# A transformer kernel's opening: x first, modulation weights in pairs, six progressive first chunks

## The diff under test

- `w_ada` is loaded a pair at a time (tile k of scale and tile k of shift, 1 MB), with one chunk of the stream behind each pair; x comes ahead of them, in two halves with a semaphore each. The two loads of gate weights (2 MB each) move from the opening to after the fourth chunk is done, ahead of chunk 8 in the queue. Constants are split, and most come later.
- The squares of x have four buffers in place of two, and 24 matmuls on a cleared tile run ahead of the statistics.
- GpSimd multiplies the eight tiles of x by the reciprocal root; ScalarE then applies gain and shift per tile (its scale and bias operands), and makes the high part; VectorE keeps the low part. VectorE makes both dots of tile k right before gain and shift of k. The list of shift dots for GpSimd is empty, so all sixteen are on VectorE.
- Six chunks in place of three are taken progressively: each step (k, d) is three matmuls, in the order of `FIRST_STEPS`. The first four chunks get buffers of their own, so the first six can be in place together. ScalarE's loop over the chunks now converts chunks from 6 on.
- The copies for masks and tables go behind the opening on VectorE, and the two sines behind it on ScalarE.

```diff
 ADA = 24
-ADA_GROUPS = ((8, 4), (12, 4), (0, 2), (2, 2), (4, 2), (6, 2), (16, 4), (20, 4))
+ADA_GATES = ((16, 4), (20, 4))
+FIRST = 6
+FIRST_STEPS = ([(0, 0), (0, 1), (1, 0), (1, 1), (0, 2), (1, 2)] + [(2, d) for d in range(3)] + [(k, 3) for k in range(3)]
+               + [(3, d) for d in range(4)] + [(k, 4) for k in range(4)] + [(4, d) for d in range(5)] + [(k, 5) for k in range(5)]
+               + [(k, d) for k in range(5, 8) for d in range(6)])
...
 
-        KEPT_AT = {"p2": (16, 24, 64, 72, 80, 32, 40, 88), "p6": ("w0", "w1", 64, 72, 0, 32, 40, 8),
...
         POSI = at("POSI", OFF_T + 11 * 2 * KB, [P, SEQ], I32)
-        SQ = at("SQ", OFF_U + 16 * KB, [P, 2, SEQ])
+        SQ = at("SQ", OFF_U + 16 * KB, [P, 4, SEQ])
...
+        PHASE_OF = {d: ("p1", d) for d in range(4)}
         for phase, d0 in (("p2", D_P2), ("d1", D_D1 + 16), ("p6", D_P6), ("d2", D_D2 + 16), ("pg", D_PG)):
...
                 sp.dma_start(RAW[:, slot, :], a["stream"][source]).then_inc(raw_here[slot], 16)
 
-            def load_ada(n):
-                m, many = ADA_GROUPS[n]
+            def load_pair(k):
+                sp.dma_start(WADA[:, k:k + KT + 1:KT, :],
+                             a["w_ada"][0:2 * DM].rearrange("(s m p) k -> m p s k", s=2, p=P)[k]).then_inc(pair_here[k], 16)
+
+            def load_gates(n):
+                m, many = ADA_GATES[n]
                 sp.dma_start(WADA[:, m:m + many, :],
-                             a["w_ada"][m * P:(m + many) * P].rearrange("(m p) k -> p m k", p=P)).then_inc(ada_here[n], 16)
+                             a["w_ada"][m * P:(m + many) * P].rearrange("(m p) k -> p m k", p=P)).then_inc(pair_here[n], 16)
 
             sp.dma_start(CROW[:, :], a["c"].partition_broadcast(P)).then_inc(c_here, 16)
-            sp.dma_start(VECS[:, :], a["vecs"]).then_inc(vecs_here, 16)
             for k in range(2):
                 sp.dma_start(X[:, 4 * k:4 * k + 4, :],
-                             a["x"][4 * k * P:(4 * k + 4) * P].rearrange("(k p) n -> p k n", p=P)).then_inc(x_here, 16)
-            load_ada(0)
-            load(0, 0)
-            load_ada(1)
-            load(1, 1)
-            load(2, 2)
-            for n in range(2, 6):
-                load_ada(n)
-            load(3, 3)
-            for n in range(6, 8):
-                load_ada(n)
-            for d in range(SLOTS, N_DENSE):
+                             a["x"][4 * k * P:(4 * k + 4) * P].rearrange("(k p) n -> p k n", p=P)).then_inc((x_here, x_rest)[k], 16)
+            for n in range(4):
+                load_pair(n)
+                load(n, n)
+            load_pair(4)
+            sp.wait_ge(w_lo, 1)
+            load(4, 0)
+            load_pair(5)
+            sp.wait_ge(w_lo, 2)
+            load(5, 1)
+            load_pair(6)
+            load_pair(7)
+            for d in range(6, N_DENSE):
+                if d == 8:
+                    sp.wait_ge(mm, 4)
+                    for n in range(2):
+                        load_gates(n)
                 if d - SLOTS in PHASE_OF:
                     sp.wait_ge(w_lo, d - SLOTS + 1)
                 else:
...
+            wait(pool, E["x_rstd"], 2)
+            for k in range(KT):
+                E["x_scaled"].mark(nc.gpsimd.tensor_tensor(X[:, k, :], X[:, k, :], T[6][:, :], ALU.mult))
+            for m in POOL_SHIFTS:
+                pool.wait_ge(pair_here[m], 16)
+                E["x_scaled"].mark(nc.gpsimd.tensor_tensor(WADA[:, m, :], WADA[:, m, :], CROW[:, :], ALU.mult))
             fetch(VEC2[:, :], a["vec2"], tabs_here)
             fetch(PE2[:, :, :], a["pe2"], tabs_here)
             fetch(CMASK[:, :, :, :], a["cmask"], tabs_here)
-            wait(pool, E["ada_dot"], 16)
+            wait(pool, E["u_t"], KT)
...
-                wait(act, E["x_stats"], k - 1)
-                return E["x_sq"].mark(f(SQ[:, k % 2, :], src, ACT.Square))
+                wait(act, E["x_stats"], k - 3)
+                return E["x_sq"].mark(f(SQ[:, k % 4, :], src, ACT.Square))
 
             def rms(bank, tile):
 
                 wait(act, E["x_stats"], KT)
                 table_set(EXP_LN_SET)
-                E["x_ln"].mark(f(tile[:, :], bank[:, :], ACT.Ln, scale=1.0 / DM, bias=EPS))
-                wait(act, E["x_ln"], 1)
+                E["x_rstd"].mark(f(tile[:, :], bank[:, :], ACT.Ln, scale=1.0 / DM, bias=EPS))
+                wait(act, E["x_rstd"], 1)
                 E["x_rstd"].mark(f(tile[:, :], tile[:, :], ACT.Exp, scale=-0.5))
 
-            for dst, src, here in ((POSI[:, :], a["positions"].partition_broadcast(P), pos_here),
+            for dst, src, here in ((VECS[:, :], a["vecs"], vecs_here),
+                                   (ONES, a["const"][:, 2, :], vecs_here),
                                    (COLS[:, :], a["cols"], pos_here),
-                                   (CONST[:, :, :], a["const"], const_here),
-                                   (T[0][:, 0:4 * P], a["tri_mask"], const_here)):
+                                   (POSI[:, :], a["positions"].partition_broadcast(P), pos_here)):
                 act.dma_start(dst, src).then_inc(here, 16)
             act.wait_ge(c_here, 16)
             E["silu_c"].mark(f(CROW[:, :], CROW[:, :], ACT.Silu))
-            act.wait_ge(x_here, 32)
             for k in range(KT):
+                act.wait_ge(x_here if k < 4 else x_rest, 16)
                 squares(X[:, k, :], k)
             rms(B[5], T[6])
+            hi_of_weights(0)
+
+            def u_full(k):
+
+                if k in POOL_SHIFTS:
+                    wait(act, E["x_scaled"], KT + POOL_SHIFTS.index(k) + 1)
+                    E["ada_dot"].mark(f(WADA[:, k, :], WADA[:, k, :], ACT.Copy, accum_out=DOTS[:, k:k + 1]))
+                wait(act, E["x_scaled"], k + 1)
+                wait(act, E["gain_cols"], k + 1)
+                E["u_t"].mark(f(X[:, k, :], X[:, k, :], ACT.Identity, scale=GS[:, k:k + 1], bias=MOD[:, k:k + 1]))
+
+            def u_high(k):
+
+                wait(act, E["u_t"], k + 1)
+                E["u_hi"].mark(f(UH[:, k, :], X[:, k, :], ACT.Copy))
+
+            for k in range(KT):
+                u_full(k)
+                u_high(k)
+                if k < 5:
+                    hi_of_weights(k + 1)
+                if k == 3:
+                    for dst, src in ((CONST[:, 0:2, :], a["const"][:, 0:2, :]), (CONST[:, 3:5, :], a["const"][:, 3:5, :]),
+                                     (T[0][:, 0:4 * P], a["tri_mask"])):
+                        act.dma_start(dst, src).then_inc(const_here, 16)
+            wait(act, E["angle"], 1)
+            wait(act, E["converted"], 2)
             act.wait_ge(tabs_here, 16 * 3)
-            hi_of_weights(0)
-            wait(act, E["converted"], 1)
-            wait(act, E["angle"], 1)
             E["sines"].mark(f(T[1][:, :], T[8][:, :], ACT.Sin))
             E["sines"].mark(f(T[0][:, :], T[8][:, :], ACT.Sin, scale=0.5))
-            hi_of_weights(1)
-            hi_of_weights(2)
-            for k in range(KT):
-                wait(act, E["u_t"], k + 1)
-                wait(act, E["shift"], k // 2 + 1)
...
-            hi_of_weights(3)
+            wait(act, E["sines"], 2)
 
             for d in range(32):
-                if 4 <= d + 2 < 32:
+                if FIRST <= d + 2 < 32:
                     hi_of_weights(d + 2)
...
+            E["converted"].mark(v.memset(UH[:, KT - 1, :].bitcast(F32), 0.0))
...
-            dve.wait_ge(const_here, 16 * 2)
+
+            def dots(m):
+                E["ada_dot"].mark(stt(WADA[:, m, :], WADA[:, m, :], 1.0, CROW[:, :], ALU.mult, ALU.mult,
+                                      accum_out=DOTS[:, m:m + 1]))
+
+            def modulation(k):
+
+                dve.wait_ge(pair_here[k], 16)
+                dots(KT + k)
+                if k not in POOL_SHIFTS:
+                    dots(k)
+                wait(dve, E["ada_dot"], 2 * k + 2)
+                chain.done(tt(MOD[:, k:k + KT + 1:KT], DOTS[:, k:k + KT + 1:KT], VECS[:, V_BADA + k:V_BADA + k + KT + 1:KT], ALU.add))
+                E["gain_cols"].mark(stt(GS[:, k:k + 1], MOD[:, KT + k:KT + k + 1], 1.0, VECS[:, V_GPRE + k:V_GPRE + k + 1],
+                                        ALU.add, ALU.mult))
+
+            def gate_modulation(first, end):
+                for n, (m, many) in enumerate(ADA_GATES):
+                    if m == first:
+                        dve.wait_ge(pair_here[n], 32)
+                for m in range(first, end):
+                    dots(m)
+                wait(dve, E["ada_dot"], end)
+                chain.done(tt(MOD[:, first:end], DOTS[:, first:end], VECS[:, V_BADA + first:V_BADA + end], ALU.add))
+
+            def u_low(k):
+
+                wait(dve, E["u_hi"], k + 1)
+                E["u_lo"].mark(tt(UL[:, k, :], X[:, k, :], UH[:, k, :], ALU.subtract))
+
+            wait(dve, E["silu_c"], 1)
+            dve.wait_ge(vecs_here, 32)
+            modulation(0)
+            lo_of_weights(0)
+            modulation(1)
+            u_low(0)
```

(116 more changed lines are left out.)

## The program it belongs to

```python
# x: [1, 512, 1024] f32   c: [1, 1024]   w_ada: [1024, 3072]   w_in: [1024, 3864]
mod = jax.nn.silu(c) @ w_ada[l] + b_ada[l]
shift, scale, gate = jnp.split(mod, 3, axis=-1)
h = rmsnorm(x, g_pre[l]) * (1.0 + scale[:, None, :]) + shift[:, None, :]
proj = h @ w_in[l]
...   # retention with rotary positions, sparse attention, gates
y = rmsnorm(mixed @ w_out[l], g_post[l])
x = x + gate[:, None, :].astype(x.dtype) * y
...   # the second block: feed-forward, two attentions, feed-forward, a last gated projection
```

## The kernel as it stood

| what | before |
|---|---|
| median of the timed runs | 1532.15 us (1529.62 to 1534.60) |
| the profiled execution's span | 1528.3 us |
| TensorE busy | 1455.9 us, 95% of the span |
| VectorE busy | 835.5 us, 55% |
| ScalarE busy | 685.4 us, 45% |
| GpSimd busy | 203.5 us, 13% |
| first chunk product starts | 40.40 us |
| TensorE busy from 40.4 to 59.5 us / 59.5 to 67.1 us | 18.14 of 19.10 us / 6.79 of 7.60 us |
| TensorE busy from 72 to 160 us | all of it |
| one low part of u (VectorE) | about 0.7 us |

### Profiler output for the unedited kernel

One profiled execution on the slowest core, in us unless ns is written; L12 is line 12 of the kernel. 1 busy time (PEld: TensorE's weight loads), 2 busy tenths in 40 slices (PEclk: granted clock), 3 DMA queues, 4 the chain that ended last, 5 costly groups with the idle time before them and its releaser, 6 DMA issues.

```text
span 1528.3 us, 21948 instructions
## 1 busy us (share of the span) xinstructions
PE 1455.9 (95%) x8504; PEld 1229.4 (80%) x8504; DVE 835.5 (55%) x1444; ACT 685.4 (45%) x1303; POOL 203.5 (13%) x319
## 2 busy tenths in 40 slices
PE   4899999899999999999999999989999999999997
PEld 2788876678988888888898787769888888888997
DVE  5777736776555444432275576574754444422374
ACT  4554535677542222231263566676432323222463
POOL 0000000443410000000040222451300000000121
PEclk9999999899999999999999999999999999999998
DMA  9633340003123233333414221402033323332321
GB/s 372 234 97 97 120 170 10 1 2 119 48 70 96 96 96 96 96 97 96 127 39 152 70 69 42 149 31 99 13 106 96 99 95 97 98 111 90 118 84 56
DMA packets 41970, 147.23 MB, mean 96 GB/s; under 512 B 4624, under 2 KB 6688, under 8 KB 41504
## 3 DMA queue, kind: packets, MB, share of 16 engines
q1 hardware_dynamic: 38240, 129.55, 26.0%
q0 software_dynamic: 3072, 15.71, 2.7%
q10 hardware_dynamic: 576, 0.85, 0.2%
HBM read 141.91 MB, written 4.19 MB: 96 GB/s over the span
## 4 chain that ended last, share of the span: by engine, by line
PE 83%; DVE 8%; ACT 5%; issue 2%; DMA 1%; POOL 0%; SPq 0%; DVEq 0%; ACTq 0%; POOLq 0%
PE B L279 25%; PE B L280 25%; PE B L281 25%; PE B L1732 2%; PE B L1968 1%; ACT T L608 1%; PE B L1811 1%; DVE AL L1336 1%; DVE WADA L1134 1%; DVE X L1099 1%; PE B L1711 1%; DVE WL L1088 1%; ACT AH L608 1%; DMA X<-in_x 1%; DVE UL L1106 1%
## 5 line engine op out<-in xcount | busy, mean ns | idle before, releaser
L279 PE MATMUL B<-UH,WH 128*128 128x512 f32 (+1 forms) x1120 | 422.2, 377 | 16.5 <-DVE UL L1143 6.4
L280 PE MATMUL B<-UL,WH 128*128 128x512 f32 (+1 forms) x1120 | 417.5, 373 | 0.0
L281 PE MATMUL B<-UH,WL 128*128 128x512 f32 (+1 forms) x1120 | 417.5, 373 | 0.0
L279 PEld LDWEIGHTS B<-UH,WH 128*128 128x128 f32 x1120 | 212.8, 190 | 57.6 <-DVE UL L1106 8.4
L608 ACT ACTIVATE WH<-RAW 128x1024 fp32r<-128x1024 f32 x178 | 186.6, 1052 | 126.6 <-DMA RAW<-in_stream 108.3
L281 PEld LDWEIGHTS B<-UH,WL 128*128 128x128 f32 x1120 | 212.7, 190 | 36.7
L280 PEld LDWEIGHTS B<-UL,WH 128*128 128x128 f32 x1120 | 212.9, 190 | 35.6
L1088 DVE TENSOR_TENSOR WL<-RAW,WH 128x1024 fp32r<-128x1024 f32 x98 | 120.5, 1234 | 155.4 <-ACT WH L608 155.1
L608 ACT ACTIVATE T<-B 128x256 f32<-128x256 f32 (+3 forms) x207 | 96.6, 467 | 131.9 <-PE B L281 80.1
L1413 DVE TENSOR_TENSOR WL<-RAW,WH 128x1024 fp32r<-128x1024 f32 x80 | 98.0, 1226 | 76.7 <-ACT WH L608 74.0
L608 ACT ACTIVATE T<-T 128x512 f32<-128x512 f32 (+3 forms) x131 | 68.7, 525 | 131.9 <-DVE T L1417 119.2
(11 more groups left out here) (338 smaller groups left out, 2865.2 us busy)
## 6 DMA issues: line engine op xcount, KB each, us to landing
RAW<-in_stream SPq DMA_DIRECT2D x202, 512.0 KB, 3.5
WADA<-in_w_ada SPq DMA_DIRECT2D x4, 2048.0 KB, 19.3
RAW<-in_stream SPq DMA_DIRECT2D x16, 384.0 KB, 3.3
WADA<-in_w_ada SPq DMA_DIRECT2D x4, 1024.0 KB, 18.4
W<-in_w POOLq DMA_DIRECT2D x2, 2048.0 KB, 11.0
X<-in_x SPq DMA_DIRECT2D x2, 1024.0 KB, 10.2
DECAY<-in_decay POOLq DMA_DIRECT2D x1, 2048.0 KB, 8.3
X<-in_x POOLq DMA_DIRECT2D x2, 1024.0 KB, 7.5
```

Source lines behind the costliest of these rows:

```text
L279: nc.tensor.matmul(out, lh, rh, start=start, stop=False, **kw)
L280: nc.tensor.matmul(out, lh, rl, start=False, stop=False, **kw)
L281: return nc.tensor.matmul(out, ll, rh, start=False, stop=stop, **kw)
```

## Expected

TensorE was taken to bound the kernel, with VectorE full in the opening and ScalarE's copies delaying chunk 6. Chunk 6 moving from 78 to 72.5 us shortens the kernel equally, giving 1526.7 us, range 1521 to 1532.5.

## Timing with the edit

New time over old: 1.0027, so close to no change.

The changed kernel takes 1534.92 us (median of 20 runs, 1533.06 to 1536.42); the kernel before, in 20 runs beside it, 1529.76 us. The ratio is 1.0027, 95% interval 1.0020 to 1.0034: 0.27% slower, where 1526.7 us and a gain were forecast.

What follows compares the result with a forecast made beforehand.

Steps and rivals of the forecast that it cites:

- the way to the other side: GpSimd's products slow VectorE's dots and pauses keep TensorE's clock low until past 45 us: chunk 6 near 80, kernel 1534 us.
- VectorE's stretch: In the opening, VectorE is full from near 24 us with dots, small operations and low parts: 31 us, last u near 55.
- ScalarE's order: Copies for chunks 0 to 3 (9.6 us) precede chunk 6's conversion: it starts 12.1 us after the first chunk's last step.
- chunk 8 is in time: Chunks 7 and 8 are converted in time, although the gates' 4 MB now go ahead of chunk 8.
- From VectorE to TensorE's late steps: After the last u near 55 us, TensorE owes six chunks' late steps, 0.69 us each; first chunk ends near 59.5 to 60.5.
- The sum: Start of chunk 6 moves from 78 to 72.5 us, gaining 5 to 6 us of some 20 the earlier start seems to offer.

## Afterwards

### Why the prediction was wrong

- **The main cause: GpSimd's products stretched VectorE's work.** The change makes the eight products of x with its reciprocal root on GpSimd, from 20.6 to 35.4 us, while VectorE is the engine that everything waits for. The prediction costed them at 1.8 us each, found that they stay ahead of the dots, and counted nothing for VectorE; it named the contention as the way to the other side, with 1534 us. That is the step that failed: VectorE's stretch was summed as 31 us of undisturbed operations. In the trace seven of VectorE's operations in this stretch are longer by about 1 us each, whatever their own size: a dot takes 2.31 instead of 1.22 us, a sum of 128x2 takes 1.11 instead of 0.16, and the dot right behind the last product takes 1.21 again. With the products cut to 8 columns VectorE's low parts came 8.4 us earlier, of which 7.6 are stretching (the last low part of u ended at 54.5 us instead of 62.9), and the kernel took 1526.57 us instead of 1534.92. With the products on VectorE itself, work added and not removed, it took 1529.18. So 8.35 us of the time (7.6 by the ratios to the kernel before), more than the whole loss of 5.2, is the price of these products on GpSimd.
- **What the durations look like.** VectorE's stretched dots start 2.2 us apart, and the 0.16 us operations 1.1 us apart: each waits about 1.07 us more than it works. Eight such turns of GpSimd (8 x 1.07 = 8.6) and VectorE's own operations between them (about 6 us) fill the 14.8 us of the products. This reads as the two engines taking turns with the whole of an operation; it is worked out from the spacing, and GpSimd's own spans are too rough to show it singly. One operation fell out of the pattern: a low part of 128x512 at 29.63 us, right behind a stretched operation, took its plain 0.68 us. The Trainium skill, "SBUF — State Buffer", section "Who interferes with whom", says that the two engines contend only for a shared port pair, which is an exclusive lock, and that a VectorE instruction with two SBUF inputs contends there with a GpSimd instruction that reads SBUF. All seven stretched operations have two SBUF inputs, and the trace agrees: a 128x2 operation of VectorE waits as long as a 128x1024 one. That the port is the cause was not tested by itself.
- **ScalarE's order: right.** This step of the prediction said that the copies of the swapped halves of four chunks stand ahead of the conversion of chunk 6, so that chunk 6 starts 12.1 us behind the end of the first chunk and TensorE waits 8 or 9 us. The copies started at 69.02 us, chunk 6 at 81.05, which is 12.0 us later, and the wait was 8.73. With chunks 6 and 7 converted ahead of the copies the wait at chunk 6 was gone, 4.7 us came back at chunk 8, and the kernel took 1531.68 us, 3.2 less. That chunk 8 is in time, as the prediction had it, holds only while TensorE waits at chunk 6: with that wait gone, chunk 8's load, behind the gates' 4 MB, landed at 83.5 us, as late as the copies ended.
- **The clock behind that wait: missed.** The sum ended where chunk 6 starts. The granted clock was 0.55 in the 6 us behind the wait, and twelve matmuls took 5.46 us for 2.8, so 2.7 us more. With 36 matmuls put into the wait, the clock stayed at 1.00 and the kernel took 1532.43 us, 2.5 us less. The Trainium skill, "TensorE: Matmul & The Clock Gate", section "Part 1: The HAM clock gate", has the array at 1.2 GHz when it has been idle and at 2.4 GHz when busy. The trace agrees: starts 0.43 us apart behind the wait, 0.23 later.
- **From VectorE to TensorE's late steps: partly missed.** The prediction took the end of the last low part of u, forecast for 55 us, and added TensorE's late steps. In the changed kernel that low part ended at 62.9 and held up nothing: TensorE last waited for the low part of chunk 2, which ended at 39.1 us, and was busy from 39.27 until chunk 5 was done, so the first chunk's last step ended near 69.0 by TensorE's own backlog. Its first 14 matmuls there, up to 45.4 us, started 0.43 us apart instead of 0.23 (granted clock 0.51 from 39 to 45.6), which is 2.8 us. That is the other half of the way to the other side that the prediction named, a lower clock until past 45 us. With the products cut, the low part of chunk 2 ended at 30.7, the clock was at 1.00 from 39 us on and the first chunk ended at 59.5, inside the 59.5 to 60.5 of the prediction.
- **The sum.** Forecast: chunk 6 at 72.5 against 78 before. Measured: 81.05, plus 2.7 for the clock. With the products cut chunk 6 started at 71.57, 9.5 us earlier: 8.4 by which VectorE's low parts came earlier, and 1.1 in TensorE's work behind them (the 2.8 at the lower clock, less pauses that TensorE still has there with the products cut). That this run's 1526.57 us are the 1526.7 forecast for the change is in part luck. The forecast is 5.4 us below a median before of 1532.15 from three runs, while the kernel before took 1530.87 beside this run, so the gain was 4.3 (3.5 by the ratio, 0.9977). The clock behind the wait, which the sum left out, was made up by that lower base and by a start 0.9 us earlier than forecast. In the same way VectorE's first low part was done in that run at 21.9 us instead of the forecast 24, and the stretch behind it took 32.6 us instead of 31.

### What to carry to other kernels

An operation given to GpSimd isn't free because GpSimd is idle: if VectorE bounds the stretch and works on two SBUF operands, count for each of its operations there a wait of about one GpSimd operation (here about 1.07 us beside products of 128x512), and compare with VectorE doing it itself (here 0.6 us). When a start is brought forward, follow the next operands in program order on each engine: TensorE stood for 8.7 us because four chunks' copies came before one conversion, and with two conversions moved ahead a wait of 4.7 us was left two chunks on, where the load was late too. And a wait of TensorE of this length is dearer than it is long: here by 2.5 us on 8.7.

### What the runs showed of the hardware beyond expectation

- Stretching doesn't scale with VectorE's operation: 0.16 became 1.11 and 1.18 us, 0.68 became 1.76 in one case of two, 1.22 became 2.31 beside GpSimd's products of 128x512.
- When TensorE comes to its full clock in an opening with pauses varies from run to run. Three traces have the same program up to 60 us, and there its matmuls start 0.23 us apart from 45.4 us on in the changed kernel, from 43.4 with the wait filled and from 42.4 with chunks 6 and 7 converted first. What decides it is left open.
